# Layer 1 squared-ReLU MLP: where ScalarE, GpSimd and VectorE do four of their steps

**Trace summary.** The page is one execution under the profiler, slowest core; times in us unless marked ns, Lnnn a source line. Parts: engine busy times, 40 slices in busy tenths (PEclk is TensorE's granted clock), DMA queues, the critical chain, the costliest instruction groups (busy, mean ns, idle before and its releaser), DMA issues. The chain is left out here.

```text
span 2439.3 us, 38356 instructions
## 1 busy us (share of the span) xinstructions
PE 2259.3 (93%) x11430; PEld 1867.8 (77%) x11430; DVE 1772.6 (73%) x2843; ACT 1154.1 (47%) x2133; POOL 1180.1 (48%) x970
## 2 busy tenths in 40 slices
PE   4989979999999999999699798989988999999998
PEld 3768868888888888888587677767767777777776
DVE  4653687777777777777774688871798787878787
ACT  5553443333333333333443588883454454545454
POOL 0003623433333444333756576665456676767574
PEclk9999999999999999999799899999999999999999
DMA  7434113444443345444313211105111121222212
GB/s 264 177 130 177 66 52 104 122 128 118 115 129 103 112 122 132 113 114 130 124 53 121 69 37 30 35 23 207 39 44 61 61 66 63 65 64 64 65 56 87
DMA packets 106151, 234.23 MB, mean 96 GB/s; under 512 B 9425, under 2 KB 18001, under 8 KB 102737
## 3 DMA queue, kind: packets, MB, share of 16 engines
q1 hardware_dynamic: 94432, 209.57, 26.0%
q0 software_dynamic: 8704, 16.78, 4.2%
q10 hardware_dynamic: 2928, 6.82, 0.7%
HBM read 216.35 MB, written 50.33 MB: 109 GB/s over the span
## 5 line engine op out<-in xcount | busy, mean ns | idle before, releaser
L877 POOL TENSOR_TENSOR ht<-ht,l_side 128x512 f32<-128x512 f32 x112 | 152.0, 1357 | 508.0 <-ACT l_side L1004 503.8
L51 PE MATMUL l_z_ps<-nh,l_w1h 128*128 128x512 f32 (+1 forms) x816 | 292.8, 359 | 7.4 <-POOL l_w1l L58 3.4
L53 PE MATMUL l_z_ps<-nh,l_w1l 128*128 128x512 f32 (+1 forms) x816 | 291.7, 357 | 0.0
L52 PE MATMUL l_z_ps<-nl,l_w1h 128*128 128x512 f32 (+1 forms) x800 | 285.7, 357 | 0.0
L1308 DVE SCALAR_TENSOR_TENSOR ht<-l_yy_ps,mod,ht 128x512 f32<-128x512 f32 x336 | 233.9, 744 | 10.8 <-PE l_yy_ps L1624 9.9
L58 POOL TENSOR_TENSOR l_w1l<-early,l_w1h 128x512 fp32r<-128x512 f32 x104 | 142.0, 1372 | 147.5 <-ACT l_w1h L2198 147.5
L2783 PE MATMUL l_yy_ps<-l_ah,l_w2h 128*128 128x512 f32 x448 | 180.8, 404 | 34.8 <-DVE ht L2563 34.6
L58 POOL TENSOR_TENSOR l_w2l<-l_w2f,l_w2h 128x512 fp32r<-128x512 f32 x128 | 167.7, 1316 | 58.3 <-ACT l_w2h L2208 54.6
L3506 POOL TENSOR_TENSOR sc<-sc,den 128x640 f32<-128x640 f32 (+1 forms) x128 | 149.5, 1200 | 89.1 <-DVE den L3588 89.1
L2085 POOL TENSOR_TENSOR ht<-ht,l_side 128x512 f32<-128x512 f32 x112 | 157.8, 1409 | 56.5 <-ACT l_side L2251 56.5
L1622 PE MATMUL l_yy_ps<-l_ah,l_w2h 128*128 128x512 f32 x448 | 178.4, 398 | 6.1 <-DVE ht L1308 6.1
(11 more groups left out here) (339 smaller groups left out, 6503.7 us busy)
## 6 DMA issues: line engine op xcount, KB each, us to landing
l_aw<-ada SPq DMA_DIRECT2D x128, 256.0 KB, 2.9
maw<-ada SPq DMA_DIRECT2D x24, 1024.0 KB, 5.2
l_w1f<-w SPq DMA_DIRECT2D x32, 512.0 KB, 3.6
l_w2f<-w SPq DMA_DIRECT2D x32, 512.0 KB, 4.1
sums<-w SPq DMA_DIRECT2D x32, 512.0 KB, 5.1
sums<-w POOLq DMA_DIRECT2D x32, 512.0 KB, 8.2
early<-w SPq DMA_DIRECT2D x50, 256.0 KB, 2.7
l_w2f<-w SPq DMA_DIRECT2D x48, 256.0 KB, 2.7
```

The costliest lines, as they stand in the source:

```text
L51: pe.matmul(out, lh, rh, start=first, stop=False)
L52: pe.matmul(out, lh, rl, start=False, stop=False)
L53: return pe.matmul(out, ll, rh, start=False, stop=last)
```

**Timings so far.**

| | us |
|---|---|
| median of three runs | 2445.23 (2444.38 to 2446.97) |
| the profiled execution, its own time | 2440.84 |
| its span, first to last instruction | 2439.3 |
| PE busy | 2259.3 (93%) |
| DVE busy | 1772.6 (73%) |
| POOL busy | 1180.1 (48%) |
| ACT busy | 1154.1 (47%) |

**Reference program.**

```python
def _sq_relu_mlp(h, w1, w2):
    return jnp.square(jax.nn.relu(h @ w1)) @ w2
...
h_lat = h_lat + g2 * _sq_relu_mlp(_modulate(_rms_norm(h_lat, norm2_g[i]), sh2, sc2), mlp_w1[i], mlp_w2[i])
```

**Change tried.** On ACT, in `pair`, `high1(p, 6)` goes behind `relu(p, "B11")` and `side_read(p - 1, 4)`. On POOL, in `pair`, `add(p - 1, 4)` goes ahead of `low1(p, 6)`. At the seam the fourth sums and the low parts of T1 change places on DVE, the high parts of T1 and of T4 change places on ACT, with T4's behind `high(1, "T4")`, and DVE adds two banks of pair 1's product 0 ahead of its difference T4 instead of behind it.

```diff
@@ POOL, pair
                     low1(p, 5)
                     add(p - 1, 3)
+                    add(p - 1, 4)
                     low1(p, 6)
-                    add(p - 1, 4)
@@ ACT, pair
                     high2(p - 1, 5)
-                    high1(p, 6)
                     relu(p, "B11")
                     side_read(p - 1, 4)
+                    high1(p, 6)
@@ ACT, seam
                 high2(1, 2)
                 for j in range(HK):
-                    high_t("T4", j)
+                    high_t("T1", j)
                 high(1, "T2")
                 high(1, "T3")
                 relu(1, "B21")
                 square_last(1)
-                for j in range(HK):
-                    high_t("T1", j)
                 side_read(1, 0)
                 high(1, "T4")
+                for j in range(HK):
+                    high_t("T4", j)
                 high2(1, 3)
@@ DVE, first pair of the loop
                     low(p - 1, "T4")
                     if first:
                         for j in range(HK):
-                            low_t("T1", j)
+                            fourth_sum(j)
                     low(p - 1, "T1")
@@ DVE, seam
                 square(1, "B12")
                 for j in range(HK):
-                    fourth_sum(j)
+                    low_t("T1", j)
                 square(1, "B22")
                 diffs(1)
                 low(1, "T2")
                 low(1, "T3")
+                acc(1, 0, (0, 1))
                 diff(1, "T4")
-                acc(1, 0)
+                acc(1, 0, (2, 3))
```

**Effect.** New time over old: 0.987, so faster.

The changed kernel takes 2414.26 us (median of four runs, 2413.27 to 2415.26), the kernel before on the same chip 2446.10 (2444.38 to 2447.30): a ratio of 0.987, 95% interval 0.9853 to 0.9887. Forecast were 2412.6 and a range of 2405 to 2425.

A forecast was written before the change was run, and what follows sets the result against it. PE was taken as the bound, pausing 1.90 us a pair at product 5 for DVE's late addition. Loop 26.9, spell 1.55 and seam with pair 2 4.1 sum to 32.6 us: 2445.23 - 32.6 = 2412.6, range 2405 to 2425.

The forecast's parts named there:

- The pause goes, wholly: Loop, group 1 of product 5: PE's pause vanishes, 2.07 us a pair, 26.9 us for pairs 3 to 15.
- The spell at 2309.95: Loop: one pair's slow matmuls, read as a lower-clock spell hanging on the pause, counted as gone, 1.55 us.
- POOL's move, without a price of its own: Loop: POOL's addition for product 4 runs while POOL was idle and nobody waits there; no size given.
- half a pause comes back: Rival, loop: the chain behind B22's square delays product 6 or M1 about 1 us a pair; 2427 us, chance 0.13.
- The seam and pair 2: Seam and pair 2: M5's wait goes, product 2 waits anew, pair 2 loses its pause; 4.1 us gained.
- The spell of 1.5 in pair 2: Pair 2: 1.5 us of its extra length estimated as a lower-clock spell and counted as gone.
- Slower, by the pause at M1: Rival, loop: the pause moves to M1, waiting for B21's positive part, with clock spells; up to 2467 us, chance 0.05.

The follow-up runs named there:

- e5: Kernel before, with the positive part of B11 alone put ahead of operand 6's high part on ACT; 2419.35 us.
- e8: Changed kernel, with the read of bank 3 first and then the positive part of B11 made to wait for M7; 2432.64 us.
- e2: Changed kernel with the loop's moves on ACT and POOL undone, leaving the seam's moves alone; 2445.33 us.
- e4: Kernel before, with POOL's move in the loop alone (addition for product 4 ahead of operand 6's low part); 2448.35 us.
- e6: Kernel before, with ACT's read of bank 3 alone put ahead of operand 6's high part; 2445.91 us.
- e3: Kernel before, with ACT's move in the loop alone (operand 6's high part behind the positive part of B11 and the read of bank 3); 2419.74 us.
- e1: Kernel before, with the loop's moves on ACT and POOL and the seam as it was; 2410.92 us.
- e10: The whole change measured again, on one chip with a repeat of the loop's moves alone; 2412.88 us.
- e7: Changed kernel, with the read of bank 3 ahead of the positive part of B11, both ahead of operand 6's high part; 2409.38 us.

**Why the prediction was right.**

The sum was 32.6 us; the traces show 32.63, the medians 31.84. That closeness is in part luck: two terms were mis-sized in opposite directions.

- **The pause goes, wholly:** right in mechanism. The positive part was forecast to start 4.48 us before product 5 and did (2129.53, 2134.01); e5 and e8 show that it alone holds the pause. The size was 2.2 a pair, not 2.07: from M1 of pair 4 to the end it was 524.31 and is 496.46, 27.85 less; without the spell of 1.55 that is 2.19 for each of twelve pauses, and 28.5 for thirteen, against 26.9. I had taken the length of a pair without a pause from 165 matmuls of 0.2307 that began with the slow restart after one.
- **The spell at 2309.95:** 1.55 forecast. After the change no pair from 4 on has one. In before, e2, e4 and e6, all with the 1.90 pause, one pair among those from 4 on is some 1.5 longer by seven or eight matmuls at the lower level, each time another (pairs 13, 5, 10 and 15). The Trainium skill, "TensorE: Matmul & The Clock Gate", section "Part 1: The HAM clock gate", says that the gate runs free of the kernel's start. The place agrees with that, as it differs in each run; the price did not vary, once in each of the four.
- **POOL's move, without a price of its own:** the step that failed, though the sum hid it. "Nobody waits for it there" was true of the addition itself. It missed that a POOL step shifted in time lands on DVE: e3 shows that ACT's move alone is worth 0.50 less a pair, 610.09 - 603.83 = 6.3 us in all, while POOL's move alone (e4) gives nothing. The rival "half a pause comes back" is close to this: it had a wait of about 1 us at product 6 or M1, e3 shows 0.50 a pair through product 1, and the second move is what kept it away.
- **The seam and pair 2:** 4.1 forecast. From M1 of pair 2 to M1 of pair 4 it was 91.92 and is 87.04; less pair 3's 2.19, 2.7 us are won. By its steps: T1's low parts 3.17 (forecast 3.1) and M1 unmoved (+21.16, +21.26); M5 without a wait; product 2 at +33.08, 3.63 earlier (3.6). Then two sizes fail. M7 is 1.36 earlier, not 2.2: the slow matmuls moved from M5 to product 2, and DVE's T3 low parts were ready later than M7 was due. The spell of 1.5 in pair 2, counted as gone, is there again behind product 6's waits (1.14 and 0.40, forecast 1.7). e1 beside e10 shows the sum of it: this term's part for the seam was worth nothing or less once the loop's pause was out. Without the seam's moves e1 wins 3.8 us over the same stretch (91.92 against 85.89, less 2.19).
- **Slower, by the pause at M1:** did not come; M1 has no idle row in the loop.

Why e1's pair 2 is shorter is seen in part: both kernels have T3's low parts through at nearly the same moment, and T4's take 4.68 in the whole change against 3.65 in e1, because POOL's two low parts of weights start earlier (+53.01 against +54.29) and lie upon two of the four instead of one. In e1 these are the rows:

```profile
1860.58 3.65 DVE L2498 SCALAR_TENSOR_TENSOR nl<-l_nf,nh 128x512 fp32r<-128x512 f32 x4
```
```profile
1862.16 3.24 POOL L58 TENSOR_TENSOR l_w1l<-early,l_w1h 128x512 fp32r<-128x512 f32 x2 [1.39 <-ACT l_w1h L2198]
```

POOL's two start 0.91 us after product 5 does in both kernels, since operand 6 waits for M7: the gain at M7 is what moves them onto T4's low parts. That this alone makes the 1 us was not isolated.

**What to carry to other kernels.**

An instruction that waits late holds all behind it: put what is needed first ahead of it, and check the room with the distance to its reader, which here was right to 0.1 us. A step on an engine that nobody waits for still has a price if it shares a resource with the engine that is waited for; moving it decides on whom it falls. Before crediting a gain at one place, ask whether the next queue that PE depends on (here DVE's in pair 2) is empty enough to pass it on, and what else the earlier end sets off.

**What the runs showed of the hardware that was not expected.**

- A pause of PE costs 0.24 to 0.31 us more than its idle row, whether that is 1.90, 1.38 or 0.24 us; 0.11 of it is a slow restart, 0.17 is how the row is counted.
- DVE's low part of 128 x 512 mostly takes one of two times: 0.67 to 0.69 us where no POOL step was under way at its start, and 1.75 to 1.78 where one had just begun (0.3 to 0.5 us before, for T4's in e1 and in the whole change). T4's four take 3.65 in e1, where one of them met a POOL step, and 4.68 in the whole change, where two did.
- In e7 product 2 waited 3.27 us, as in the whole change (3.31), but no matmul at the lower level came behind it, and M6 of pair 2 came at +36.12 instead of +37.52. M7 then waited 3.04 us for T3's low parts, with seven matmuls at the lower level behind it, and the end was the same, +604.71.
